# The second mixer's output product started inside the recurrence's tail

## The diff under test

The high parts of seven blocks, 4 to 7 and 0 to 2, and of both first weight tiles are made by ScalarE as soon as the last unit's `RM` banks are read. GpSimd makes the low part of the first weight tile and of those seven blocks after it has issued the store of the final states, and that of the second tile after the store has landed. The last gate's matmuls are issued ahead of the last outputs; ScalarE copies their result to SBUF (`last_gate`), and VectorE multiplies with that copy in one operation where it took two from PSUM. The eighth part is that of block 3, its low part from VectorE. The order of the rows of `w_out` follows the order of the blocks. The parts lie at other addresses, and the barrier between recurrence and output product is gone.

```diff
-        y1_hi, y1_lo = parts("y1_hi", 10256, KD, T), parts("y1_lo", 15376, KD, T)
+        y1_hi, y1_lo = parts("y1_hi", 15360, KD, T), parts("y1_lo", 20480, KD, T)
...
+        def chunk_of_y1(pe):
+
+            def chunk(kk):
+                if kk < KD - 1:
+                    pe.wait_ge(src_lo["pool"], 2 * BY_POOL + kk + 1)
+                else:
+                    pe.wait_ge(src_lo["dve"], 2 * (KD - BY_POOL) + KD + 1)
+            return chunk
...
-            todo += [(END, [("mean", "dve", 2), ("var", "act", 2), ("gate", "dve", 2)])]
+            todo += [(END, [("gate", "act", 2), ("mean", "dve", 2), ("var", "act", 2)])]
...
# scan_pe
             for r in range(ROUNDS):
                 chain(LAST, r)
+            for g in range(2):
+                round_of((END, "gate", g), scan_w[:, HP - 1, 2 * P:3 * P], lg)
             outputs(LAST)
...
             for g in range(2):
                 round_of((END, "var", g), head_ones, rkv[:, HP - 1, :])
-            for g in range(2):
-                round_of((END, "gate", g), scan_w[:, HP - 1, 2 * P:3 * P], lg)
+
+            wait(emptied["act"], entry[END, "var", 1][2])
+            wait(emptied["dve"], entry[END, "mean", 1][2])
...
# scan_act
+            wait(emptied["dve"], entry[LAST, "RM", 2][2])
+            tile_hi(act, cd["out"], 0, 0)
+            tile_hi(act, cd["out"], 0, 1)
+            for n in range(KD - 1):
+                nc.scalar.activation(y1_hi[:, n, :], ycat1[:, Y1_OF[n], :], ACT.Copy).then_inc(src_hi, 1)
+            for g in range(2):
+                take_bank((END, "gate", g), half(last_gate, g), half_bank((END, "gate", g)))
             tail_square(END, HP - 1)
             tail_root(END)
+            act.wait_ge(last_y, 1)
+            nc.scalar.activation(y1_hi[:, KD - 1, :], ycat1[:, Y1_OF[KD - 1], :], ACT.Copy).then_inc(src_hi, 1)
+
+
+        Y1_OF = (4, 5, 6, 7, 0, 1, 2, 3)
+        last_gate = rkv[:, 0, :]
+        last_y = sem("last_y")
...
# scan_dve
             tail_add(HP - 1)
-            tail_gate(END, HP - 1)
+            st.wait()
+            wait(emptied["act"], entry[END, "gate", 1][2])
+            y = ycat1[:, HP - 1, :]
+            nc.vector.tensor_tensor(y, y, last_gate, ALU.mult).then_inc(last_y, 1)
...
# scan_pool
             pool.dma_start(io["new_state"], fins).then_inc(fin_out, 16)
+            tile_lo(pool, cd["out"], 0, 0)
+            for n in range(KD - 1):
+                pool.wait_ge(src_hi, 3 * KD + n + 1)
+                pool.tensor_tensor(y1_lo[:, n, :], ycat1[:, Y1_OF[n], :], y1_hi[:, n, :], ALU.subtract).then_inc(src_lo["pool"], 1)
             pool.wait_ge(fin_out, 16)
+            tile_lo(pool, cd["out"], 0, 1)
...
# TensorE's program
-            pass_gate(pe, 2)
-            last_product_pe(pe, cd["out"], KD, y1_hi, y1_lo, 2, chunk_of_ycat(pe, 1), with_sum=False)
-            ffn_pe(pe, 1)
-            pass_gate(pe, 3)
+            last_product_pe(pe, cd["out"], KD, y1_hi, y1_lo, 2, chunk_of_y1(pe), with_sum=False)
+            ffn_pe(pe, 1)
+            pass_gate(pe, 2)
...
# ScalarE's program
-            pass_gate(act, 2)
-            tile_hi(act, cd["out"], 0, 0)
-            source_hi(act, ycat1, y1_hi, range(KD))
-            tile_hi(act, cd["out"], 0, 1)
             act.wait_ge(mod_done, 12)
...
# VectorE's program
-            pass_gate(dve, 2)
-            source_lo(dve, "dve", 3 * KD, ycat1, y1_hi, y1_lo, range(KD))
+            dve.wait_ge(src_hi, 4 * KD)
+            nc.vector.tensor_tensor(y1_lo[:, KD - 1, :], ycat1[:, Y1_OF[KD - 1], :], y1_hi[:, KD - 1, :],
+                                    ALU.subtract).then_inc(src_lo["dve"], 1)
...
# GpSimd's program
-            pass_gate(pool, 2)
-            for s in range(2):
-                tile_lo(pool, cd["out"], 0, s)
             last_parts_pool(pool, cd["out"], KD, 2, ffn[1, 0, "up"])
...
# layout on the host
-    io["w_out"] = np.concatenate([tile_out(w, KD) for w in a["w_out"]])
+
+    turned = a["w_out"][1].reshape(KD, P, D)[[4, 5, 6, 7, 0, 1, 2, 3]].reshape(D, D)
+    io["w_out"] = np.concatenate([tile_out(w, KD) for w in (a["w_out"][0], turned)])
```

More of the change, by code:

```diff
@@ L551, in chunk_of_ycat @@
             return lambda kk: pe.wait_ge(src_lo["dve"], before + kk + 1)
-        def source_hi(act, a, hi, ks):
-            for k in ks:
-                nc.scalar.activation(hi[:, k, :], a[:, k, :], ACT.Copy).then_inc(src_hi, 1)
+        def chunk_of_y1(pe):
[5 more added lines that the diff above has]
+            return chunk
         def source_lo(eng, who, turn, a, hi, lo, ks):
@@ L2475, in _ @@
             ffn_act(act, st, 1)
-            pass_gate(act, 3)
+            pass_gate(act, 2)
             root_act(act, 5, KD, 0)
@@ L2514, in _ @@
             ffn_dve(dve, st, 1)
-            pass_gate(dve, 3)
+            pass_gate(dve, 2)
             final_dve(dve, st, 5)
@@ L2538, in _ @@
             ffn_parts_pool(pool, 1)
-            pass_gate(pool, 3)
+            pass_gate(pool, 2)
 def tile_out(w, k):
```

## What the kernel has to compute

```python
# recurrence, after both directions
y = y_f + y_b
yc = y - jnp.mean(y, -1, keepdims=True)
yn = yc * lax.rsqrt(jnp.mean(yc * yc, -1, keepdims=True) + GN_EPS)
yn = yn.reshape(bsz, n, C_DIM) * ln_g + ln_b
out = (yn + bonus.reshape(bsz, n, C_DIM)) * g
# mixer
out = jnp.concatenate([yc, yd], -1) @ w_out
# layer
x = x + m[2] * out
x = x + m[5] * conv_ffn(adaln(x, norm2_g, m[3], m[4]), *ffn)
```

## Baseline

| | before |
|---|---|
| median of three runs (lowest, highest) | 2008.76 us (2007.27, 2010.91) |
| the profiled execution's own time | 2010.19 us |
| its span in the profile | 2008.4 us |
| mean granted TensorE clock, as a share of full speed | 0.973 |
| TensorE matmul busy | 1881.7 us, 94% |
| VectorE, ScalarE, GpSimd busy | 1041.9, 754.7, 594.1 us |

### One profiled run, no edit

One profiled execution on the slowest core, in us unless ns is written; L12 is line 12 of the kernel. 1 busy time (PEld: TensorE's weight loads), 2 busy tenths in 40 slices (PEclk: granted clock), 3 DMA queues, 4 the chain that ended last, 5 costly groups with the idle time before them and its releaser, 6 DMA issues.

```text
span 2008.4 us, 43738 instructions
## 1 busy us (share of the span) xinstructions
PE 1881.7 (94%) x18252; PEld 1727.4 (86%) x18252; DVE 1041.9 (52%) x1834; ACT 754.7 (38%) x1180; POOL 594.1 (30%) x327
## 2 busy tenths in 40 slices
PE   5899899999999996999997998989789999999996
PEld 3765699999999995977876887878689999999996
DVE  4497755442144515757656566666455443144423
ACT  4111345552155423327544332323244553145521
POOL 2300153444244443211111111111044444344442
PEclk8999899999999998999998999999889999999998
DMA  8666332222222221121020000000022222122221
GB/s 344 258 259 234 141 126 77 77 84 73 67 73 73 89 69 49 43 66 43 33 70 2 3 3 3 3 3 3 7 73 65 75 79 85 62 74 73 81 75 64
DMA packets 35345, 159.67 MB, mean 80 GB/s; under 512 B 3937, under 2 KB 4449, under 8 KB 28561
## 3 DMA queue, kind: packets, MB, share of 16 engines
q1 hardware_dynamic: 32832, 152.02, 21.4%
q10 hardware_dynamic: 1872, 3.61, 0.5%
q0 software_dynamic: 512, 2.13, 0.3%
HBM read 154.73 MB, written 3.01 MB: 79 GB/s over the span
## 4 chain that ended last, share of the span: by engine, by line
PE 84%; DVE 7%; ACT 3%; issue 3%; POOL 2%; DMA 2%; SPq 0%; DVEq 0%; PEldq 0%; PEld 0%; POOLq 0%; ACTq 0%
PE ps L220 18%; PE ps L221 18%; PE ps L222 18%; PE ps L1862 10%; PE ps L1901 2%; PE ps L692 2%; PE ps L682 2%; PE ps L1841 2%; PE ps L366 2%; DMA arena<-in_mod_w 2%; PE ps L1202 1%; PE ps L1437 1%; PE ps L1439 1%; PE ps L1438 1%; PE ps L1985 1%
## 5 line engine op out<-in xcount | busy, mean ns | idle before, releaser
L259 POOL TENSOR_TENSOR w_lo<-wslot,w_hi 128x1024 fp32r<-128x1024 f32 x130 | 316.5, 2435 | 698.6 <-ACT w_hi L254 698.6
L222 PE MATMUL ps<-xa_hi,w_lo 128*128 128x322 f32 (+1 forms) x1408 | 436.1, 310 | 0.0
L220 PE MATMUL ps<-xa_hi,w_hi 128*128 128x322 f32 (+1 forms) x1408 | 436.0, 310 | 0.0
L221 PE MATMUL ps<-xa_lo,w_hi 128*128 128x322 f32 (+1 forms) x1408 | 435.0, 309 | 0.0
L220 PEld LDWEIGHTS ps<-xa_hi,w_hi 128*128 128x128 f32 x1408 | 265.8, 189 | 0.2
L221 PEld LDWEIGHTS ps<-xa_lo,w_hi 128*128 128x128 f32 x1408 | 265.3, 188 | 0.2
L222 PEld LDWEIGHTS ps<-xa_hi,w_lo 128*128 128x128 f32 x1408 | 265.1, 188 | 0.0
L254 ACT ACTIVATE w_hi<-wslot 128x1024 fp32r<-128x1024 f32 x130 | 137.8, 1060 | 333.9 <-PE ps L222 274.4
L1862 PE MATMUL ps<-arena 64*64 64x64 f32 (+2 forms) x5760 | 243.0, 238 | 15.0 <-DVE arena L2169 12.6
L1862 PEld LDWEIGHTS ps<-arena 64*64 64x64 f32 x5760 | 214.4, 135 | 31.3 <-DVE arena L2169 16.7
L220 PE MATMUL ps<-hid_hi,d_hi 128*128 128x320 f32 x704 | 218.0, 310 | 3.9 <-POOL hid_lo L1082 3.9
(11 more groups left out here) (208 smaller groups left out, 3320.7 us busy)
## 6 DMA issues: line engine op xcount, KB each, us to landing
arena<-in_mod_w SPq DMA_DIRECT2D x48, 1024.0 KB, 6.8
wslot<-in_ffn_up SPq DMA_DIRECT2D x88, 512.0 KB, 3.4
wslot<-in_ffn_down SPq DMA_DIRECT2D x32, 704.0 KB, 4.1
wslot<-in_cd_w SPq DMA_DIRECT2D x22, 512.0 KB, 3.5
wslot<-in_w_out SPq DMA_DIRECT2D x16, 512.0 KB, 3.5
wslot<-in_ab_w SPq DMA_DIRECT2D x12, 512.0 KB, 7.8
x<-in_x_fm SPq DMA_DIRECT2D x2, 1280.0 KB, 9.1
out_y<-arena ACTq DMA_DIRECT2D x8, 320.0 KB, 2.4
```

The lines of the kernel that those rows point to most:

```text
L220: nc.tensor.matmul(out, wh[:, m], hi[:, kk, t], start=(kk == 0), stop=False)
L221: nc.tensor.matmul(out, wh[:, m], lo[:, kk, t], start=False, stop=False)
L222: last = nc.tensor.matmul(out, wl[:, m], hi[:, kk, t], start=False, stop=(kk == k_all - 1))
L259: pool.tensor_tensor(wl[:, :], wslot[:, s, 0:tile_cols[base]], wh[:, :], ALU.subtract).then_inc(lo_ready, 1)
```

## Forecast, written ahead of the run

The prediction took TensorE as the bound around the change, with a hole ahead of its product. The first tile ending 8.8 us earlier, less 0.5 us for GpSimd's traffic, left 8.3 us: 2000.4 us, range 1997.0 to 2004.0.

## On the chip

New time over old: 0.9964, so close to no change.

| | before | after |
|---|---|---|
| median of eight runs (lowest, highest) | 2008.93 us (2007.20, 2010.91) | 2001.32 us (2000.20, 2003.79) |
| ratio, 95% interval | | 0.9964 [0.9955, 0.9973] |
| profiled execution, its span | 2010.19, 2008.4 us | 2000.20, 1998.4 us |
| mean granted clock | 0.973 | 0.976 |
| TensorE matmul busy | 1881.7 us | 1880.1 us |

The change takes 7.6 us off, 0.36%. TensorE works as long as before; what shrank is its idle time. The profiled execution of after ends the last step of the recurrence 3.3 us earlier than that of before (1436.97 against 1440.24). It is as far ahead before anything that the change moves has begun (VectorE's last two readings of `RM` start at 1428.79 against 1432.04), so the two spans overstate the gain; the medians count.

What follows compares the result with a forecast made beforehand.

Steps and rivals of the forecast that it cites:

- a hole: Ahead of the output product: TensorE busy 1.89 us in the 12 us from 1450; seven of eight blocks would fill it.
- The end of the product's first weight tile: Output product's start: first tile's 48 matmuls end near 1462.3, 8.8 us before the earlier kernel's 1471.1.
- GpSimd's traffic: In the tail: GpSimd making low parts beside VectorE may cost VectorE's chain 0.5 us.
- The early gate: Ahead of the last outputs: gate matmuls, 2.34 us at the low clock, join the chain; charged an estimated 1.6 us.
- The eighth block's low part: End of VectorE's chain: last block gated at about 1459.5, copy and subtraction about 1.6 us, part there at 1461.2.
- wait 1.4 us for the eighth block: Product's start: TensorE starts near 1452, ends 42 matmuls at about 1459.8, before the eighth part at 1461.2.
- way to a slower kernel: Tail: GpSimd stretches VectorE's chain and itself by half, TensorE waits at low clock; about 2014 us, chance slower 0.03.
- Behind the second tile the forecast was right: After the product's start: what follows is TensorE's and moves forward whole, so some 8.3 us stay.

## Afterwards

### Why the prediction held, with two terms that were wrong

The kernel became faster because 42 of the 48 matmuls of the output product's first tile now run while VectorE normalises the last block, in a hole where TensorE had been busy for 1.9 of 12 us. Forecast were 8.3 us, 2000.4 in all; measured were 7.6 us, 2001.32 (ratio 0.9964 [0.9955, 0.9973]). That the filling is the cause is shown: with all else of the change kept and only those matmuls held back until the eighth block is ready, the kernel took 2008.41 us against 2009.0 before, a ratio of 0.9996 [0.9987, 1.0005]. The shorter path without the barrier and the earlier splits of parts and weights, which could have explained the gain as well, gave no part of it alone that the medians tell from nothing (0.6 us; 1.8 us by the second tile's end in one trace).

The end of the product's first weight tile was forecast 8.8 us earlier, and 0.5 us of that were given to GpSimd's traffic. Counted from the last step of the recurrence it came 22.9 us behind it, where it had been 31.4 (1471.61 in the trace before): 8.5 us earlier. Two terms inside that sum were wrong, and they offset each other, so the number came nearer than its terms.

- **The early gate was charged 1.6 us.** The forecast let the matmuls of the last block's gate, now ahead of the outputs, lengthen the chain from the last step to the first reciprocal by that much. They took 2.5 us and held the outputs back by 2.0, but the chain went from 10.1 to 9.1 us, as TensorE's granted clock was high for the mean and variance matmuls (1.34 us each, 2.50 before). So they did not lengthen the chain. How far they shorten it is open: in the kernel with the 42 matmuls held back, with the same early gate, the clock fell again ahead of the variance matmuls and the stretch was 10.4 us. With the gate's matmuls put back behind the variance it was 10.1, and that kernel took 1999.94 us, so no measurable part of the gain is the early gate's.
- **GpSimd's traffic was charged 0.5 us.** It cost 2.5: VectorE's normalising multiply took 3.37 us instead of 0.83. It ended 0.69 us behind GpSimd's subtraction for the second weight tile. In the forecast's own times the seven low parts end near 1456 and the multiply is due then, 4.3 us behind the first reciprocal; for the subtraction of 2.4 us that follows there the sum had no more than these 0.5 us. With GpSimd's subtractions moved ahead of the store of the states the multiply took 0.82 us, and the kernel 1995.70 us.

The eighth block's low part was forecast 21.0 us behind the last step, 21.5 with GpSimd's term, and it ended 20.8 us behind it. That is luck, for another path set it. With the gate's matmuls behind the variance and with the 42 matmuls held back, the reciprocals began 10.1 and 10.4 us behind the last step instead of 9.1, and the eighth low part still ended after 20.7 us. In all three kernels GpSimd begins its sequence (store, first weight tile, seven low parts, second weight tile) right behind the last step and ends it 16.0 to 16.1 us after that step, and the multiply ends 0.69 us behind that. With the subtractions moved ahead the eighth low part ended after 18.2 us.

The Trainium skill (SBUF — State Buffer, "Who interferes with whom") states that a VectorE instruction with two inputs in SBUF contends with a GpSimd instruction that reads SBUF, that whoever issues first has the shared ports for the whole instruction, and that the other fully blocks. The trace agrees with the block, 3.37 us for 0.83. On the order it agrees only in part: by the records the multiply began at 1450.40, while GpSimd's seventh low part ran until 1450.72, but GpSimd's next subtraction, which began at 1450.69, went ahead of the waiting multiply as well; here the records decide.

A step that was missing followed from both terms. The forecast had TensorE start 11.8 us behind the last step, wait 1.4 us for the eighth block and keep the high clock. It started 9.2 us behind the last step, as the chain was shorter, but the eighth block came no earlier, as the multiply was longer. So it waited 3.7 us, the clock was at its low level from 1457.8 to 1463.4, and 20 matmuls went at 0.27 us instead of 0.147, 2.4 us, of which 1.7 fell on the second tile. That is why 8.5 us at the end of the first tile are 6.8 at the end of the second by the traces (38.4 to 31.65 us behind the last step). To the end of the execution it stays at 6.7 in these traces, of one execution each; the medians of eight differ by 7.6. The forecast named this fall of the clock, and the stretching of VectorE's chain by GpSimd, only as its way to a slower kernel, at about 2014 us; both came, and the kernel was still faster. Behind waits of 1.2 us (subtractions moved ahead) and 0.3 us (gate last) the clock stayed high. Behind the second tile the forecast was right: the trace shows no further wait of TensorE for the next 160 us, and what was left there stayed.

### What to carry to other kernels

Filling a hole of the bounding engine pays by the work put into it, less what the preparation costs the chain beside it: here 42 matmuls gave 7.6 us, and 5.6 us more came when GpSimd's share of the preparation moved out of that chain's way (with the store of the states behind it). Moving the preparation alone gave nothing that the medians show. Before giving GpSimd work beside a VectorE chain, look for VectorE instructions with two SBUF inputs in that chain, and for the longest beside the median of such an instruction: the kernel before already showed 3,001 ns beside 814. Where an engine off the critical path follows a sequence of its own, work out when that ends: here it set the eighth block's time whatever VectorE's chain did before. Count a wait of TensorE with the clock that it may lose: the wait that was 2.5 us longer cost 5 us.

### What the runs showed of the hardware

- A two-input VectorE multiply of 128x640 took 0.83 us alone and 3.37, 2.31 and 1.96 us when GpSimd's subtraction lay beside it. In all three it ended 0.69 us behind the end of the subtraction, less than its own 0.83 us, so it was held until the subtraction was all but done. In the kernel before, two subtractions of VectorE (0.81 us alone) took 2.44 and 3.00 us and ended 0.68 us behind GpSimd's. VectorE's reciprocals and its addition from PSUM ran beside GpSimd's subtractions at the duration that they had before (4.19 and 0.82 us).
- Inside the product's dense stream TensorE's clock fell to its low level behind a wait of 3.7 us and not behind one of 1.2 us. It fell without so long a wait, too: at the product's start in the changed kernel the matmuls from 1446.6 to 1449.8 started 0.27 us apart (granted clock 0.50), behind the tail's short groups of matmuls with waits of 0.9, 1.4 and 0.6 us ahead of them, during which the clock had been high (1.00 from 1441 to 1446).
- In the tail the clock's course differed between kernels with the same early gate: with the change it was high for mean and variance matmuls (1.34 us each), and with the 42 matmuls held back it fell between them (1.34, then 2.50 us). The 36 output matmuls took 1.54 and 2.03 us there, and 2.19 us with the gate last; the chain to the reciprocals was 9.1, 10.4 and 10.1 us.
